# Norms whose sums and factors are columns, spread over the partitions by small matmuls

## The chip, the cores and the metric

The kernel runs on one core of one Trainium2 chip. The metric is the time of one execution in microseconds (us) of device time. The core has five engines with a queue each: TensorE (PE) for matrix products, VectorE (DVE), ScalarE (ACT), GpSimd (POOL) and SyncE (SP), which here issues most of the transfers. They run side by side and wait for each other through semaphores.

## What is computed

Two transformer layers in float32 on 512 tokens of width 1024. The parts that the change touches lie in the first layer: the layer norm inside its convolution branch, the root mean square norm ahead of the second half (norm 2, whose result is multiplied by the query weights of the expert lookup), and the first top-16 searches of that lookup.

```python
def layernorm(x, g, b):
    mu = jnp.mean(xf, axis=-1, keepdims=True)
    var = jnp.mean(jnp.square(xf - mu), axis=-1, keepdims=True)
    y = (xf - mu) * lax.rsqrt(var + EPS) * g + b

def conformer_conv(u, lw):
    ...
    g = layernorm(g + lw['conv_b'], lw['conv_ln_g'], lw['conv_ln_b'])
    return jax.nn.silu(g) @ lw['w_conv_o']

# first_block
xs = xs + g1 * token_mixer(hx, lw, rope, k_c, v_c)
hx = modulate(rmsnorm(xs, norm2_g[l]), sh2, sc2)      # norm 2
xs = xs + g2 * peer_ffn(hx, lw)

# peer_ffn, per chunk of 128 tokens
q = (xc @ wq).reshape(PEER_CHUNK, PEER_HEADS, 2, PEER_HALF)
s = jnp.einsum('thpd,hpnd->thpn', q, keys)
s_top, i_top = lax.top_k(s, PEER_TOPK)                # 16 of 128, per head and half
best_s, best_pos = lax.top_k(cand_s, PEER_TOPK)
```

## The kernel before

**Layout.** Activations lie with the features on the 128 partitions and the 512 tokens along the free axis: a tensor of width 1024 is 8 tiles (`KT`) of 128x512. The mean over the features of a token is then a sum over partitions and tiles.

**Panels.** The weights come as panels of 128x1024, one for each tile of outputs. SP loads a panel into the ring `raw` (4 slots). ACT rounds it to `whi` (`hi`, L936; type fp32r), DVE makes the rest `wlo = raw - whi` (`lo`, L1398), each in a ring of 2 slots (`SPLIT`), and PE multiplies 8 times three products, `whi` with the high part of the input, `whi` with its low part, `wlo` with its high part (L466 to L468; 24 products of 512 columns, "a panel"). The inputs are such pairs as well: `a_hi`/`a_lo` and `b_hi`/`b_lo`. `hi(g)` waits until panel g - 2 is used up, `lo(g)` for `hi(g)`, and the panel for `lo(g)`. Each engine's order is written out by hand in the code: every engine has a block, and an instruction waits for all those ahead of it on its engine.

**The layer norm of the convolution.** `conv` holds the 8 tiles of the convolution. PE runs gate panel 0, waits for the last tap of the convolution, and multiplies the 128x128 matrix `ones` with the 8 tiles into one bank (L739): every partition then has the sum of each token, 128x512. These products are plain float32, and the profile shows each as 2 records. Gate panels 1 and 2 follow. DVE scales the sum to the mean `nt[0]` (L1714), takes `wlo` of gate panel 2, and subtracts the mean from the 8 tiles (L1718). ACT squares them (L1154) into the 2 buffers of `sq`, PE sums the squares with `ones` in the same way (L745), ACT takes the root (L1161), and DVE the reciprocal of the 128x512 in `rstd` (L1724). Gate panels 3 to 7 follow on PE. For each tile k, DVE multiplies with the factor (L1731, `nt`), ACT applies silu with gain and shift into `sq` (L1144, `conv_act`) and rounds it to `b_hi` (L1146), and DVE makes `b_lo` (L1736). Between them ACT takes the gate panels' sigmoids (L1138) and splits (L936), and DVE the `wlo` of the panels. Sigmoid, silu and root need other tables: a table load stands in front of each change. After the last `b_lo` DVE does one `fold_half` (L1448 and L1451, a part of the modulation sums) and `lo(CO)`, and PE starts the first panel of the convolution's output product (`CO`).

**Norm 2.** During the panels `WO`, ACT squares each finished tile of `x` (L955). The squares of tiles 0 to 6 are added up in `rstd` by DVE (L1439). PE sums `rstd` and the last square with `ones` (`norm_total`, L528 and L530) into 128x512, runs `mod2_sums(6)`, which is 4 products of one column (L753), ACT takes the root of 128x512 (`norm_root`, L959), DVE the reciprocal (`norm_rstd`, L1412) and, tile by tile, `nt` (L1429) and `b_lo` (L1419), with `b_hi` by ACT (L972). The first query panels start with the first `b_lo` (`two_panels`, L484 to L486).

**Columns that are there already.** The norm of the query heads in attention (`q_stats`, L641) takes the other form of a sum: the tile of 128x128 as the stationary operand and one column of `ones` as the moving one, which leaves the sums of 128 tokens as one column, 128x1.

**Top-16 searches.** For each of 8 heads h, DVE does `axis_tops(h, 0)`, `token_picks(h - 1)`, `axis_tops(h, 1)` and `pair_tops(h)`. In between stand calls of `next_lo()`, each the `wlo` of one more panel. `top16` has one in the middle, after 2 of its 4 searches (`c == C // 2`).

## Time and profile before

| | |
|---|---|
| median of 3 runs | 2592.38 us (2581.48 to 2597.14) |
| the profiled execution, its own time | 2589.2 us |
| its span in the profile | 2587.4 us |
| mean granted clock of PE | 0.982 of full |
| PE busy (matmuls) | 2458.2 us, 95% |
| PE busy (weight loads) | 2078.4 us, 80% |
| DVE busy | 1681.6 us, 65% |
| ACT busy | 928.7 us, 36% |
| POOL busy | 744.2 us, 29% |

The profile counts from the start of the span. The layer norm of the convolution lies between about 450 and 515 us, norm 2 between 609 and 623, the searches of head 1 between 727 and 793. The granted clock is given as a share of 2.4 GHz: 1.00 is 2.4, 0.50 is 1.2 GHz. A weight load overlaps the matmul ahead of it. A matmul's length holds its way through the array: matmuls that follow each other closely start closer together than they are long.

### The profile page before, as it was taken

How to read it: one execution, taken by the hardware profiler on the slowest of the kernel's cores; microseconds unless marked ns; L12 is line 12 of the kernel's file. 1: busy time of each engine (PE TensorE's matmuls, PEld its weight loads, DVE VectorE, ACT ScalarE, POOL GpSimd, SP SyncE). 2: the span in 40 equal slices, each digit the busy share in tenths (PEclk: the TensorE clock that was granted, in tenths of full speed). 3: DMA queues.
4: the chain of work that ended last, by engine and by line, in shares of the span. 5: the costliest groups of instructions: out<-in, count | busy, mean ns of one | idle time of the engine just before them, and what ended most of it. 6: DMA issues, size and time to landing. Idle time of an engine off the chain costs nothing.

```text
span 2587.4 us, 35089 instructions
## 1 busy us (share of the span) xinstructions
PE 2458.2 (95%) x12016; PEld 2078.4 (80%) x12016; DVE 1681.6 (65%) x3142; ACT 928.7 (36%) x1319; POOL 744.2 (29%) x646
## 2 busy tenths in 40 slices
...
GB/s 251 98 74 103 329 41 130 88 200 166 83 118 134 140 133 135 146 145 137 142 145 172 192 218 351 363 363 359 363 363 288 100 39 57 89 94 95 99 95 64
DMA packets 177221, 433.59 MB, mean 168 GB/s; under 512 B 32752, under 2 KB 81904, under 8 KB 176752
## 3 DMA queue, kind: packets, MB, share of 16 engines
...
q8 instruction: 37, 0.61, 0.1%
q14 instruction: 48, 0.39, 0.0%
...
## 4 chain that ended last, share of the span: by engine, by line
PE 80%; DVE 9%; ACT 4%; another core or an unknown queue 3%; issue 2%; DMA 0%; ACTq 0%; SPq 0%; DVEq 0%
PE ps L466 16%; PE ps L468 16%; PE ps L467 16%; PE ps L801 8%; PE ps L803 8%; PE ps L802 8%; DVE wlo L1398 2%; PE ps L712 2%; DVE ar L1451 1%; ACT whi L936 1%; PE ps L696 1%; PE ps L704 1%; PE ps L781 1%; DVE ar L1513 1%
## 5 line engine op out<-in xcount | busy, mean ns | idle before, releaser
L1398 DVE TENSOR_TENSOR wlo<-raw,whi 128x1024 fp32r<-128x1024 f32 x426 | 521.6, 1224 | 623.1 <-ACT whi L936 524.7
L2239 POOL DMA_INDIRECT w_scratch<-ar x384 | 421.5, 1098 | 988.3 <-DVE wlo L1398 878.3
L936 ACT ACTIVATE whi<-raw 128x1024 fp32r<-128x1024 f32 x424 | 449.5, 1060 | 677.0 <-PE ps L803 361.4
L466 PE MATMUL ps<-b_hi,whi 128*128 128x512 f32 x1328 | 523.6, 394 | 27.0 <-DVE wlo L1398 26.6
L468 PE MATMUL ps<-b_hi,wlo 128*128 128x512 f32 x1328 | 520.3, 392 | 1.3 <-issue 1.3
L467 PE MATMUL ps<-b_lo,whi 128*128 128x512 f32 x1328 | 520.0, 392 | 0.3 <-issue 0.3
L801 PE MATMUL ps<-a_hi,whi 128*128 128x384 f32 x1024 | 344.7, 337 | 8.4 <-DVE a_lo L1992 5.2
L803 PE MATMUL ps<-a_hi,wlo 128*128 128x384 f32 x1024 | 343.2, 335 | 0.9 <-issue 0.7
L802 PE MATMUL ps<-a_lo,whi 128*128 128x384 f32 x1024 | 343.5, 335 | 0.6 <-issue 0.6
L466 PE MATMUL ps<-a_hi,whi 128*128 128x512 f32 x816 | 325.5, 399 | 9.0 <-DVE wlo L1398 7.2
L466 PEld LDWEIGHTS ps<-b_hi,whi 128*128 128x128 f32 x1328 | 251.4, 189 | 85.2 <-DVE wlo L1398 32.8
L468 PE MATMUL ps<-a_hi,wlo 128*128 128x512 f32 x816 | 318.6, 390 | 0.0
L467 PE MATMUL ps<-a_lo,whi 128*128 128x512 f32 x816 | 318.5, 390 | 0.0
L468 PEld LDWEIGHTS ps<-b_hi,wlo 128*128 128x128 f32 x1328 | 251.0, 189 | 55.6 <-issue 2.6
L467 PEld LDWEIGHTS ps<-b_lo,whi 128*128 128x128 f32 x1328 | 251.5, 189 | 52.0 <-issue 0.4
L1225 ACT ACTIVATE ar<-ps 128x512 f32<-128x512 f32 x128 | 76.6, 598 | 433.7 <-PE ps L468 346.0
L801 PEld LDWEIGHTS ps<-a_hi,whi 128*128 128x128 f32 x1024 | 192.9, 188 | 11.1 <-DVE a_lo L1992 6.4
L2215 POOL DMA_INDIRECT ar<-panels,ar x128 | 152.8, 1194 | 151.1 <-DVE nt L2008 97.7
L802 PEld LDWEIGHTS ps<-a_lo,whi 128*128 128x128 f32 x1024 | 193.1, 189 | 2.1 <-issue 2.1
L803 PEld LDWEIGHTS ps<-a_hi,wlo 128*128 128x128 f32 x1024 | 193.1, 189 | 1.7 <-issue 1.7
L2222 POOL DMA_INDIRECT ar<-gelu_scratch,ar x128 | 169.4, 1323 | 86.8 <-DMA gelu_scratch<-ar 48.0
L466 PEld LDWEIGHTS ps<-a_hi,whi 128*128 128x128 f32 x816 | 153.7, 188 | 46.9 <-DVE wlo L1398 10.5
(265 smaller groups left out, 2996.2 us busy)
## 6 DMA issues: line engine op xcount, KB each, us to landing
...
gelu_scratch<-ar ACTq DMA_DIRECT2D x128, 256.0 KB
...
ar<-w_scratch SPq DMA_DIRECT2D x128, 192.0 KB
ar<-gelu_scratch SPq DMA_DIRECT2D x128, 192.0 KB
...
```

Of the source, the lines that this page charges most:

```text
L466: pe.matmul(bank, w_h, hi[:, k, :], start=(k == 0), stop=False)
L467: pe.matmul(bank, w_h, lo[:, k, :], start=False, stop=False)
L468: last = pe.matmul(bank, w_l, hi[:, k, :], start=False, stop=(k == KT - 1))
L801: pe.matmul(ps[:, d, 0:cols], w_h, hi[:, at, 0:cols], start=first, stop=False)
L802: pe.matmul(ps[:, d, 0:cols], w_h, lo[:, at, 0:cols], start=False, stop=False)
L803: end = pe.matmul(ps[:, d, 0:cols], w_l, hi[:, at, 0:cols], start=False, stop=last)
L936: act.activation(whi[:, u % SPLIT, :], raw[:, u % RAW, :], ACT.Copy).then_inc(hi_ready, 1)
L1225: act.activation(ge_slot[:, u, :], ps[:, u, :], ACT.Gelu).then_inc(bank_free, 1)
L1398: dve.tensor_tensor(wlo[:, u % SPLIT, :], raw[:, u % RAW, :], f32(whi[:, u % SPLIT, :]), ALU.subtract).then_inc(lo_ready, 1)
L2215: nc.gpsimd.indirect_dma_start(v_rows[:, s % VS, :], None, v_table, bass.IndirectOffsetOnAxis(vals[:, column(s)].bitcast(U32), 0)).then_in ...
L2222: nc.gpsimd.indirect_dma_start(g_pick[:, s:s + 1], None, gelus_, bass.IndirectOffsetOnAxis(offs[:, column(s)], 0)).then_inc(gpick_in[h % 2 ...
L2239: nc.gpsimd.indirect_dma_start(experts, bass.IndirectOffsetOnAxis(offs[:, k:k + 1], 0), vals[:, k:k + 1], None)\
```

## The change

The line numbers of the rows below are those of each kernel's own file, so the same code has L466 before and L467 in the changed one.

**Layer norm of the convolution.** The two sums are taken as columns: the 128x128 part of the data is the stationary operand, one column of `ones` the moving one, 32 products of one column in place of 8 of 512. Mean and factor are worked out on 128x4 (`mean_col`, `inv_col`). `spread_columns` brings such a 128x4 to all partitions: 4 products of 128 columns, with the column repeated 128 times as stationary and the identity as moving operand, into bank 5. DVE reads mean and factor from that bank. The mean is spread ahead of gate panel 1, the factor behind gate panel 3 (the squares' sum stays behind gate panel 2). The reciprocal moves ahead of `lo(GC + 4)`. The rounding of silu's result to `b_hi` goes from ACT to DVE.

**Norm 2.** The same: 4 and 4 products of one column, root and reciprocal on 128x4 (`root_col`), and a spread into bank 5, from which `nt` is made. `mod2_sums(6)` stands behind the spread.

**Searches.** For head 1 alone, a `next_lo()` stands between `token_picks(0)` and `axis_tops(1, 1)`, and that in the middle of the latter's `top16` is left out.

**Semaphores.** `rope_in`, `keys_in` and `dist_in` become one, `tables_in`, with waits for 16, 32 and 48; the four `mod2_in` become two, of two transfers each.

```diff
@@ PE, layer norm of the convolution
+            def spread_columns(cols):
+                for t in range(TT):
+                    last = pe.matmul(ps[:, 5, t * P:(t + 1) * P], cols[:, t:t + 1].to_broadcast([P, P]), ident, start=True, stop=True)
+                last.then_inc(cv_spread, 1)
+
             for k in range(KT):
-                last = pe.matmul(ps[:, 4, :], ones, conv[:, k, :], start=(k == 0), stop=(k == KT - 1))
+                for t in range(TT):
+                    last = pe.matmul(ps[:, 4, t:t + 1], conv[:, k, t * P:(t + 1) * P], ones[:, 0:1], start=(k == t == 0), stop=(k == KT - 1 and t == TT - 1))
             last.then_inc(cv_sum, 1)
+            pe.wait_ge(cv_mu, 1)
+            spread_columns(mean_col)
             gate_panel(1)
             gate_panel(2)
             for k in range(KT):
                 pe.wait_ge(cv_sq, k + 1)
-                pe.matmul(ps[:, 5, :], ones, sq[:, k % 2, :], start=(k == 0), stop=(k == KT - 1)).then_inc(cv_used, 1)
-            for k in range(3, KT):
+                for t in range(TT):
+                    last = pe.matmul(ps[:, 4, t:t + 1], sq[:, k % 2, t * P:(t + 1) * P], ones[:, 0:1], start=(k == t == 0), stop=(k == KT - 1 and t == TT - 1))
+                last.then_inc(cv_used, 1)
+            gate_panel(3)
+            pe.wait_ge(cv_rstd, 1)
+            spread_columns(inv_col)
+            for k in range(4, KT):
                 gate_panel(k)
@@ PE, norm 2
-            norm_total(2, rstd[:, :])
+            pe.wait_ge(sq_used, 3 * KT - 1)
+            for t in range(TT):
+                pe.matmul(ps[:, 4, t:t + 1], rstd[:, t * P:(t + 1) * P], ones[:, 0:1], start=(t == 0), stop=False)
+            pe.wait_ge(sq_ready, 3 * KT)
+            for t in range(TT):
+                last = pe.matmul(ps[:, 4, t:t + 1], sq[:, (KT - 1) % 2, t * P:(t + 1) * P], ones[:, 0:1], start=False, stop=(t == TT - 1))
+            last.then_inc(sq_used, 1)
+            pe.wait_ge(rstd_ready, 3)
+            for t in range(TT):
+                last = pe.matmul(ps[:, 5, t * P:(t + 1) * P], root_col[:, t:t + 1].to_broadcast([P, P]), ident, start=True, stop=True)
+            last.then_inc(root_out, 1)
             pe.wait_ge(mod_done, 4)
             mod2_sums(6)
@@ ACT
                 act.activation(sq[:, k % 2, :], nt[:, k % 2, :], ACT.Silu, bias=col("ln_b", k), scale=col("ln_g", k)).then_inc(cv_act, 1)
-                act.wait_ge(cv_act, k + 1)
-                act.activation(b_hi[:, k, :], sq[:, k % 2, :], ACT.Copy).then_inc(cv_hi, 1)
...
-            act.activation(rstd[:, :], ps[:, 5, :], ACT.Sqrt, bias=EPS, scale=1.0 / D).then_inc(cv_rt, 1)
+            act.activation(inv_col, ps[:, 4, 0:TT], ACT.Sqrt, bias=EPS, scale=1.0 / D).then_inc(cv_rt, 1)
...
-            norm_root(2, rstd[:, :])
+            act.wait_ge(sq_used, 3 * KT)
+            act.activation(root_col, ps[:, 4, 0:TT], ACT.Sqrt, bias=EPS, scale=1.0 / D).then_inc(rt_ready, 1)
@@ DVE
             dve.wait_ge(cv_sum, 1)
-            dve.tensor_scalar(nt[:, 0, :], ps[:, 4, :], 1.0 / D, None, ALU.mult).then_inc(cv_mu, 1)
+            dve.tensor_scalar(mean_col, ps[:, 4, 0:TT], 1.0 / D, None, ALU.mult).then_inc(cv_mu, 1)
             lo(GC + 2, 2)
-            dve.wait_ge(cv_mu, 1)
+            dve.wait_ge(cv_spread, 1)
             for k in range(KT):
-                dve.tensor_tensor(conv[:, k, :], conv[:, k, :], nt[:, 0, :], ALU.subtract).then_inc(cv_xc, 1)
+                dve.tensor_tensor(conv[:, k, :], conv[:, k, :], ps[:, 5, :], ALU.subtract).then_inc(cv_xc, 1)
             fold_half(0, 0)
             lo(GC + 3, 3)
             fold_half(0, 1)
+            dve.wait_ge(cv_rt, 1)
+            dve.reciprocal(inv_col, inv_col).then_inc(cv_rstd, 1)
             lo(GC + 4, 0)
-            dve.wait_ge(cv_rt, 1)
-            dve.reciprocal(rstd[:, :], rstd[:, :]).then_inc(cv_rstd, 1)
-            dve.wait_ge(cv_rstd, 1)
+            dve.wait_ge(cv_spread, 2)
             dve.wait_ge(cv_xc, KT)
...
-                    dve.tensor_tensor(nt[:, k % 2, :], conv[:, k, :], rstd[:, :], ALU.mult).then_inc(cv_t, 1)
+                    dve.tensor_tensor(nt[:, k % 2, :], conv[:, k, :], ps[:, 5, :], ALU.mult).then_inc(cv_t, 1)
                 if k % 3 == 1:
                     lo(GC + 5 + k // 3, 1 + k // 3)
                 if k:
+                    dve.wait_ge(cv_act, k)
+                    dve.tensor_copy(b_hi[:, k - 1, :], sq[:, (k - 1) % 2, :]).then_inc(cv_hi, 1)
                     dve.wait_ge(cv_hi, k)
...
-            norm_rstd(2)
-            norm_apply(2, x, ..., b_hi, b_lo, middle=lambda: lo(WQ + 1, 1))
+            norm_rstd(2, root_col)
+            dve.wait_ge(root_out, 1)
+            norm_apply(2, x, ..., b_hi, b_lo, r=ps[:, 5, :], middle=lambda: lo(WQ + 1, 1))
...
-                    if c == C // 2:
+                    if c == C // 2 and not low_ahead[0]:
                         next_lo()
...
+                if h == 1:
+                    next_lo()
+                low_ahead[0] = h == 1
                 axis_tops(h, 1)
+                low_ahead[0] = False
```

PE between gate panels 0 and 1, before. L466 to L468 are the three products of a panel, `ar` is the arena in which `conv` lies, `sm` holds `ones` and `ident`, `ps` is PSUM.

```order
L468 MATMUL ps<-a_hi,wlo 128x512
L739 MATMUL ps<-ar,sm 128x512 x8
L466 MATMUL ps<-a_hi,whi 128x512
L467 MATMUL ps<-a_lo,whi 128x512
L468 MATMUL ps<-a_hi,wlo 128x512
```

The same place in the changed kernel, where `tiny` holds the 128x4 columns:

```order
L469 MATMUL ps<-a_hi,wlo 128x512
L746 MATMUL ps<-sm,ar 128x1 x32
L741 MATMUL ps<-sm,tiny 128x128 x4
L467 MATMUL ps<-a_hi,whi 128x512
L468 MATMUL ps<-a_lo,whi 128x512
```

Gate panel 1 now stands behind a sum of 32 products and behind the spread, which waits for DVE. A second L741 of 4 products stands between gate panels 3 and 4.

DVE from the fold of the modulation sums to the first tiles of silu, before (`wlo` is a panel's low part, L1448 and L1451 a `fold_half`):

```order
L1451 SCALAR_TENSOR_TENSOR ar<-ar,c_act 128x256 x7
L1398 TENSOR_TENSOR wlo<-raw,whi 128x1024
L1724 RECIPROCAL rstd<-rstd 128x512
L1731 TENSOR_TENSOR nt<-ar,rstd 128x512 x2
L1398 TENSOR_TENSOR wlo<-raw,whi 128x1024
L1736 TENSOR_TENSOR b_lo<-sq,b_hi 128x512
L1731 TENSOR_TENSOR nt<-ar,rstd 128x512
L1736 TENSOR_TENSOR b_lo<-sq,b_hi 128x512
```

and in the changed kernel:

```order
L1474 SCALAR_TENSOR_TENSOR ar<-ar,c_act 128x256 x7
L1745 RECIPROCAL tiny<-tiny 128x4
L1421 TENSOR_TENSOR wlo<-raw,whi 128x1024
L1753 TENSOR_TENSOR nt<-ar,ps 128x512 x2
L1421 TENSOR_TENSOR wlo<-raw,whi 128x1024
L1758 CAST b_hi<-sq 128x512
L1760 TENSOR_TENSOR b_lo<-sq,b_hi 128x512
L1753 TENSOR_TENSOR nt<-ar,ps 128x512
L1758 CAST b_hi<-sq 128x512
L1760 TENSOR_TENSOR b_lo<-sq,b_hi 128x512
```

The reciprocal has gone ahead of the `wlo` of gate panel 4 and is 128x4, and a cast stands in front of each `b_lo`.

PE at norm 2, before, from the last product of the panels `WO` to the first query panel:

```order
L468 MATMUL ps<-a_hi,wlo 128x512
L528 MATMUL ps<-rstd,sm 128x512
L530 MATMUL ps<-sq,sm 128x512
L753 MATMUL ps<-sm,ar 128x1 x4
L484 MATMUL ps<-b_hi,whi 128x512
```

and in the changed kernel:

```order
L469 MATMUL ps<-a_hi,wlo 128x512
L781 MATMUL ps<-sm,rstd 128x1 x4
L784 MATMUL ps<-sm,sq 128x1 x4
L788 MATMUL ps<-sm,tiny 128x128 x4
L767 MATMUL ps<-sm,ar 128x1 x4
L485 MATMUL ps<-b_hi,whi 128x512
```

The two wide products are two times four of one column, and the spread L788 has come between them and `mod2_sums(6)` (L753, now L767).

## Rows read from the trace of the kernel before

**Rows 1.** The page, part 4: the chain that ended last, shares by engine

```profile
PE 80%; DVE 9%; ACT 4%; another core or an unknown queue 3%; issue 2%; DMA 0%; ACTq 0%; SPq 0%; DVEq 0%
```

**Rows 2.** Waits of PE, 440 to 640: us in total, times, longest

```profile
PE ps L484 <- DVE b_lo L1419: 5.9, 2, 5.0
PE ps L466 <- DVE wlo L1398: 5.4, 3, 2.8
```

**Rows 3.** Timeline of PE: start, us, line; in brackets idle before, releaser

```profile
453.73 8.80 PE L739 MATMUL ps<-ar,sm 128*128 128x512 f32 x16 [3.26 <-DVE ar L1513]
461.97 0.79 PE L466 MATMUL ps<-a_hi,whi 128*128 128x512 f32 x1
...
473.27 7.60 PE L745 MATMUL ps<-sq,sm 128*128 128x512 f32 x16
480.31 0.79 PE L466 MATMUL ps<-a_hi,whi 128*128 128x512 f32 x1
```

**Rows 4.** Windows: us, busy us of PE, PEld, DVE, ACT, POOL; clock; DMA

```profile
454.10:457.40 3.30, 3.30 (x5) 1.35 (x4) 0.00 (x0) 0.00 (x0) 0.00 (x0) 0.50 0.00 0
457.50:461.50 4.00, 4.00 (x10) 1.71 (x9) 0.00 (x0) 0.00 (x0) 0.00 (x0) 1.00 0.00 0
```

**Rows 5.** Timeline of PE and its weight loads: column sums L753

```profile
511.83 0.95 PE L753 MATMUL ps<-sm,ar 128*128 128x1 f32 x8
...
616.14 1.62 PEld L753 LDWEIGHTS ps<-sm,ar 128*128 128x128 f32 x7 [0.52 <-issue]
```

**Rows 6.** Timeline of PE (one row) and windows, around other column sums

```profile
189.06 1.71 PE L641 MATMUL ps<-sm,sq 128*128 128x1 f32 x8
...
188.00:190.60 2.60, 2.60 (x10) 1.88 (x9) 1.39 (x3) 1.10 (x2) 0.00 (x0) 0.50 0.03 6
190.70:194.40 3.70, 3.70 (x10) 2.93 (x10) 3.56 (x6) 0.00 (x0) 0.00 (x0) 0.50 0.39 142
...
614.50:617.80 3.30, 3.30 (x10) 2.22 (x10) 0.79 (x1) 1.42 (x2) 0.00 (x0) 0.50 0.00 0
628.20:631.40 3.20, 3.20 (x9) 2.50 (x9) 3.11 (x5) 1.53 (x3) 0.00 (x0) 0.50 0.00 0
```

**Rows 7.** Groups of instructions, 486.3 to 514.9: busy us, mean ns, idle before

```profile
L1144 ACT ACTIVATE sq<-nt,sm 128x512 f32<-128x512 f32 x8 | 6.5, 813 | 0.0
...
L1146 ACT ACTIVATE b_hi<-sq 128x512 fp32r<-128x512 f32 x8 | 5.1, 634 | 0.3
```

**Rows 8.** Timelines of ACT, DVE and PE, from gate panel 3 to `CO`

```profile
486.39 0.60 ACT L1138 ACTIVATE ar<-ps 128x512 f32<-128x512 f32 x1 [2.05 <-PE ps L468]
...
489.25 0.82 ACT L1144 ACTIVATE sq<-nt,sm 128x512 f32<-128x512 f32 x1
...
494.89 0.60 ACT L1138 ACTIVATE ar<-ps 128x512 f32<-128x512 f32 x1
...
509.14 0.69 DVE L1736 TENSOR_TENSOR b_lo<-sq,b_hi 128x512 fp32r<-128x512 f32 x1 [0.68 <-ACT b_hi L1146]
...
514.93 0.50 PE L466 MATMUL ps<-b_hi,whi 128*128 128x512 f32 x1 [2.15 <-DVE wlo L1398]
```

**Rows 9.** Timelines at norm 2, and lines of small operations (ns min/median/max)

```profile
613.67 0.63 ACT L955 ACTIVATE sq<-x 128x512 f32<-128x512 f32 x1 [1.48 <-DVE x L1791]
...
617.01 3.35 DVE L1412 RECIPROCAL rstd<-rstd 128x512 f32<-128x512 f32 x1 [3.38 <-ACT rstd L959]
...
L1080 ACT ACTIVATE tiny<-ps x1: 198/198/198, 239.5 to 239.5; 128x32 f32<-128x32 f32 x1
...
L1914 DVE RECIPROCAL ar<-ar x8: 177/178/179, 746.6 to 1283.6; 128x4 f32<-128x4 f32 x8
...
L1510 DVE TENSOR_SCALAR ar<-ar,sm x8: 530/544/548, 61.2 to 372.9; 128x512 f32<-128x512 f32 x8
```

**Rows 10.** Timeline of DVE at the searches of head 1: two `wlo`

```profile
749.87 1.23 DVE L1398 TENSOR_TENSOR wlo<-raw,whi 128x1024 fp32r<-128x1024 f32 x1 [0.47 <-ACT whi L936]
...
755.31 1.23 DVE L1398 TENSOR_TENSOR wlo<-raw,whi 128x1024 fp32r<-128x1024 f32 x1 [2.36 <-ACT whi L936]
```

More of the change, by code:

```diff
@@ L209, in build @@
         bank_free = sem("bank_free")
-        small_in, x_in, ctx_in, rope_in, keys_in, dist_in, out_written = sems(
-            "small_in x_in ctx_in rope_in keys_in dist_in out_written")
+        small_in, x_in, ctx_in, tables_in, out_written = sems("small_in x_in ctx_in tables_in out_written")
         mod_in = [sem(f"mod_in{i}") for i in range(3)]
-        mod2_in = [sem(f"mod2_in{i}") for i in range(4)]
+        mod2_in = [sem(f"mod2_in{i}") for i in range(RAW // 2)]
         c_ready, folds2, summed2, mod_done, half_done, row_ready, cols_done = sems("c_ready folds2 summed2 mod_done half_done row_ready cols_done")
@@ L238, in build @@
             "sc_ready top_ready mx_ready p_ready rs_ready pn_ready pt_ready pt_done pv_ready ohi_ready o_ready")
-        cv_sum, cv_mu, cv_xc, cv_sq, cv_used, cv_rt, cv_rstd, cv_t, cv_act, cv_hi, cv_ready = sems(
-            "cv_sum cv_mu cv_xc cv_sq cv_used cv_rt cv_rstd cv_t cv_act cv_hi cv_ready")
+        cv_sum, cv_mu, cv_xc, cv_sq, cv_used, cv_rt, cv_rstd, cv_t, cv_act, cv_hi, cv_ready, cv_spread = sems(
+            "cv_sum cv_mu cv_xc cv_sq cv_used cv_rt cv_rstd cv_t cv_act cv_hi cv_ready cv_spread")
         mhi_ready, m_ready = sems("mhi_ready m_ready")
@@ L255, in build @@
         wg_in = [sem(f"wg_in{i}") for i in range(4)]
[L257 removed]
+        z_ready, zhi_ready, zlo_ready, y_done, y1_ready, fold_g, fold_s, root_out = sems("z_ready zhi_ready zlo_ready y_done y1_ready fold_g fold_s root_out")
         v2_feat, v2_turned, v2_done = sems("v2_feat v2_turned v2_done")
@@ L265, in build @@
         gs_ready, up_ready, act_done, dhi_ready, dlo_ready, y2_done, out_done = sems("gs_ready up_ready act_done dhi_ready dlo_ready y2_done out_done")
+        mean_col, inv_col = tiny[:, 80:80 + TT], tiny[:, 84:84 + TT]
+        root_col = tiny[:, 0:TT]
         g_pad = area(A_G, KT, GW)
@@ L373, in _ @@
             sp.wait_ge(h_ready, 2 * KT)
-            sp.dma_start(area(A_COS, 2, T), rope_d).then_inc(rope_in, 16)
+            sp.dma_start(area(A_COS, 2, T), rope_d).then_inc(tables_in, 16)
             with sp.Fori(1, (AO + RAW - KV) // 4) as i:
@@ L389, in load_mod2 @@
             def load_mod2(n, slot):
-                sp.dma_start(mod2_ring[:, slot, :], mod2_d[bass.ds(n, 1)].rearrange("a p n -> (a p) n")).then_inc(mod2_in[slot], 16)
+                sp.dma_start(mod2_ring[:, slot, :], mod2_d[bass.ds(n, 1)].rearrange("a p n -> (a p) n")).then_inc(mod2_in[slot // 2], 16)
             sp.wait_ge(o_ready, NH + 2)
@@ L414, in _ @@
             sp.wait_ge(h_ready, 3 * KT)
-            sp.dma_start(keys, keys_d).then_inc(keys_in, 16)
+            sp.dma_start(keys, keys_d).then_inc(tables_in, 16)
             with sp.Fori(1, (EV - WQ) // 4) as i:
@@ L441, in _ @@
             sp.wait_ge(z_ready, NK)
-            sp.dma_start(area(A_DIST, 2, 256), dist_d).then_inc(dist_in, 16)
+            sp.dma_start(area(A_DIST, 2, 256), dist_d).then_inc(tables_in, 16)
             with sp.Fori(0, (PANELS - SW) // 4) as i:
@@ L773, in key_scores @@
                     if isinstance(i, int) and i == v == 0:
-                        pe.wait_ge(keys_in, 16)
+                        pe.wait_ge(tables_in, 32)
                     pe.wait_ge(qk_ready, i * 4 + (v + 1))
@@ L1296, in _ @@
             norm_root(4, rstd1, 6)
-            act.wait_ge(dist_in, 16)
+            act.wait_ge(tables_in, 48)
             for n in range(1, 8):
@@ L1586, in _ @@
             early_taps(6)
-            dve.wait_ge(rope_in, 16)
+            dve.wait_ge(tables_in, 16)
             lo(KV + 3, 3)
@@ L1707, in fold_half @@
                     dve.wait_ge(summed2, 4 * (q - 1))
-                for n in range(2 * pair, 2 * pair + 2):
-                    dve.wait_ge(mod2_in[n % RAW], (q + 1) * 16)
+                dve.wait_ge(mod2_in[half], (q + 1) * 32)
                 at, ring = q % 2 * 4 + 2 * half, 2 * half
```

5 lines of the change are left out of this document (2 added, 3 removed).

## The prediction

> **What bounds the kernel now.** I read the page first: TensorE (PE) is busy 95% of the span and carries 80% of the chain that ended last [rows 1]. So an edit counts where it changes PE's work, its clock, or one of the few waits in which PE stands still. I then asked for PE's waits from 440 to 640 us, which hold the two norms of the change; the largest are two [rows 2], and the timelines place them. 5.4 us are three waits for `wlo`, in front of gate panels 6 and 7 and of the first panel of the convolution's output product, which starts at 514.93 [rows 8]. Of the 5.9 us, 5.0 stand in front of the first query panel, behind norm 2. A third, 3.3 us for the last tap, ends at 453.73 where the mean's sums begin [rows 3].
>
> Three facts carry the working.
>
> *PE's price for column sums.* A sum written wide is 16 records of 512 columns, 6.85 us at full clock (starts 0.43 apart) and 8.24 us in the profiled run, from 453.73 to the next panel at 461.97, because its first 3.7 us ran at half clock [rows 3, 4]. The kernel already has column sums, two records a product: 8 records take 0.95 us at full clock, and at half clock the loads of 7 take 1.62 us [rows 5]. With the last one's own length taken off (0.25 us for a matmul, 0.33 for a load) the step is (0.95 - 0.25) / 7 = 0.10 to 0.11 us warm and (1.62 - 0.33) / 6 = 0.213 cold. A sum of 32 products is 64 records: about 7.0 us warm, 13.6 us cold. PE saves nothing by the columns.
>
> *The clock.* After a standstill it falls to 1.2 GHz, and I look at what brought it back. The wide sum did: granted 0.50 in 454.1 to 457.4, 1.00 right after [rows 4]. Eight column records did not. From 188.0 to 190.6 PE was busy all the time, more than half of it with the columns of L641, at 0.50, and the clock stayed at 0.50 through the following 3.7 us of wide work; from 614.5 to 617.8 PE was busy all the time, half of it with L753, and the clock was still 0.50 in 628.2 to 631.4 [rows 6]. (Between 617.9 and 628 PE had gaps, so the second case is weaker.)
>
> *ACT's chain.* From 486.39 on ACT is the slow one: three tiles of silu 0.81 and copy 0.63, two table loads, a sigmoid and a `whi` split make 8.5 us per three tiles (the sigmoids of gate panels 3 and 4 stand at 486.39 and 494.89) [rows 7, 8]. PE needs 5.45 us a panel (24 records 0.227 apart; the two panels from 461.97 to 473.27 with their start come to 11.3) [rows 3].
>
> **The change, part by part.** All times are of the profiled run.
>
> 1. *Mean (PE L739).* PE starts at 453.73 with the clock about to fall. With columns that do not bring it back the 64 records last 13.3 us, plus a tail of 0.35: DVE has its column at 467.4, not 462.5 (+4.9). (462.5 is 453.73 + 8.80.) If the columns count as wide work does, 8.8 us and DVE at 462.6 (0). Then comes a round trip PE did not have: DVE scales 128x4 (0.18, as L1914 on the same shape [rows 9]), and 4 spreading products, 8 records with a full load each, take the 0.95 us of 8 column records warm, 1.8 cold [rows 5], and no more if their 128 columns pass while the next load runs. Gate panel 1 starts at 469.4 cold, or at 463.7 warm, instead of 461.97: +7.4 or +1.7.
> 2. *Behind it.* Spread and panel are wide again; I let the clock return after 3.7 us as in [rows 4], 1.9 us into gate panel 1, which costs another 0.9. Gate panel 2 ends 8.3 us late (cold case) or 1.7 late (warm case). DVE's eight subtractions wait for `cv_spread` behind `lo(GC+2)`; gate panels 1 and 2, 11 us, cover them, and if reading the mean from PSUM made each slower by a tenth they still do.
> 3. *Squares (PE L745).* Before 7.0 us for 8 tiles, 473.27 to 480.31 [rows 3], paced by the exchange with ACT. By columns the warm pace is the same, 0.86 us of PE a tile. But if columns do not hold the clock, this is a standstill to it. It had fallen by 454.1, 3.6 us after the last wide record ended (453.73 less the idle 3.26) [rows 3, 4]; so 3.8 tiles warm and 4.2 tiles at 1.71: 10.8 us, +3.8. Gate panel 3 then starts cold, half of 3.7 us: +1.85. Sum so far in the cold case: 8.3 + 3.8 + 1.85 = 13.9 us late at the end of gate panel 3, in the warm case 1.7.
> 4. *Factor.* Square root and reciprocal on 128x4 take 0.20 and 0.18 us (L1080, L1914) for 0.60 and 3.35 [rows 9], but the spread stands behind gate panel 3 on PE, so nothing of these 3.6 us is gained: `nt(0)` starts 1.1 us after that panel. ACT's first silu, released there by the sigmoid of panel 3, by `whi` and a table load, moves with the panel: 489.25 plus 13.4 to 13.9, or plus 1.7.
> 5. *Copies from ACT to DVE.* From the first silu to the first output panel before: 514.93 - 489.25 = 25.7 us. After, by DVE's order: silu 0.82; 8 pairs of cast and dependent subtraction at 1.30 (cast 0.61, between L1510's 0.54 and the subtraction's 0.69; subtraction 0.69); 6 `nt` at 0.61; 2 `wlo` at 1.2; two waits of 0.9 for ACT's table loads; then `fold_half(1, 0)` and `lo(CO)` as now, from 509.8 to 514.9 [rows 7 to 9]. Sum 0.8 + 10.4 + 3.7 + 2.4 + 1.8 + 5.1 = 24.2 us, so -1.5; with the cast at 0.54 or 0.69 between -2.1 and -0.9. `lo(GC+4)` now stands behind `cv_rt` on DVE; gate panel 3 covers it, uncovered it would cost 1.2.
>    A sentence of the Trainium skill, "VectorE: DVE Perf Modes" (Mode 2×_2P), says a single-source fp32 copy within SBUF runs at two elements a cycle; by its figures the cast would be an estimated 0.33 us and this part -3.7 instead of -1.5.
> 6. *Norm 2.* The last square is ready at 614.3 and the reciprocal runs from 617.01 to 620.36, with `nt` right behind it [rows 9]. After: 8 column records cold 1.85, root 0.2 (L1080), reciprocal 0.18, spread cold 1.85, four hand-overs of 0.05: 4.3 us behind the square, `nt` at 618.6, -1.8. The first query panel waits for just this, at full value. `mod2_sums(6)` goes behind the spread and lies in the wait. The clock may come back earlier by up to half of 3.4 us; I count 0.8. Part: -2.6, from -1.8 to -3.5.
> 7. *Low part at h = 1.* `wlo` starts at 749.87 when its `whi` is there, now as then; the first half of the top-16 work, which DVE did in the 1.9 us ahead of it, comes behind it. The next `wlo` starts at 755.31 after 2.36 us of idling for its `whi` [rows 10], which takes those 1.9 us up. PE has no wait there. 0; uncovered, the 1.9 us moved.
> 8. *Semaphores.* Merged waits on the same transfers: 0.
>
> **The sum.** Cold case: 13.6 (between 13.4 and 13.9) - 1.5 - 2.6 = +9.5. I take +9, since the fall may come later in the columns than at 454.05 (2 us less) as well as earlier. Warm case: +1.7 - 1.5 - 2.6 = -2.4. The profiled run took 2589.2 us (span 2587.4 and 1.8 around it), 3.2 under the median of three, 2592.4. +9 gives 2598 for the one and 2601 for the other; I say 2600. 1% is 26 us, about what a measurement of this kernel can tell from no change.
>
> **Rivals.**
> - *Columns warm the clock like any product.* For it: PE counts as busy in them. Against: [rows 6]. It gives -2.4: 2587 to 2590, faster than before; it decides from the point at which a column stretch shows 1.00 after 0.50.
>   The Trainium skill ("TensorE: Matmul & The Clock Gate", Part 1) says the warm-up is a budget of time and not a number of products, which is this rival; its Part 4 says of transposes that they do not count as busy the same way, which leans to mine. By the first the sum would be -2.4, by the second +9.
> - *The chain of ACT and DVE swallows the delay.* PE idles 5.4 us there anyway [rows 2]. For it: these waits. Against: the chain starts from gate panel 3 and moves with it. If the first silu could start on time, only - 1.5 - 2.6 would be left: 2585 to 2588.
> - *DVE becomes the bound* through 8 casts and their waits: +2 to +3 over my sum, 2603.
> - *The moved low part stalls PE* once, 1.9 us: the row of 755.31 speaks against it.
>
> **Chances.** Cold case 0.72, warm case 0.18, swallowed delay 0.04, DVE or a stall on top 0.06. The cold case spans 5.5 to 13 us by where the clock falls: 2595 to 2606. With the warm case, and 2 us of scatter, the range is 2587 to 2608. Faster by over 1% 0.01, slower by over 1% 0.02, within 1% 0.97: no case reaches 26 us.
>
> **What would show it.** L746 (mean) at about 13.6 us with a clock of 0.50 to its end, against 8.8; gate panel 1 near 469; L755 (squares) near 10.8 us against 7.0 with the clock falling inside it; the first output panel near 527 against 515; reciprocals of 0.18 us; norm 2's first `nt` 4.3 us behind its last square against 6.1; no PE wait near 750. A mean's sum that gets to 1.00, or squares that keep it to their end, makes the prediction wrong.

## The result, and the profile after

The changed kernel takes 2597.57 us, median of 42 runs (2587.3 to 2613.13); the kernel before takes 2592.6, median of 42 (2578.72 to 2600.63). The ratio is 1.0023, with a 95% interval from 1.0013 to 1.0033: a loss of 6.0 us (3.4 to 8.6), which is clear of noise and far under 1%. The forecast was 2600, with a range of 2587 to 2608.

The profiled execution of the changed kernel has a span of 2608.0 us against 2587.4. That is 20.6 us, far more than the medians differ. The first 700 us explain 8.5 of it; where the rest lies is said at the end of the part on the prediction's steps. So the readings below go by places early in the program, and by distances between two of them, since the mean's sums also start up to 4 us apart in these kernels (449.8 to 453.7).

The timeline of PE in the changed kernel, from the mean to the key scores (start, us, line; in brackets idle before and releaser):

```profile
453.72 13.40 PE L746 MATMUL ps<-sm,ar 128*128 128x1 f32 x64 [3.23 <-DVE ar L1536]
...
467.38 2.08 PE L741 MATMUL ps<-sm,tiny 128*128 128x128 f32 x8 [0.25 <-DVE tiny L1736]
469.11 0.77 PE L467 MATMUL ps<-a_hi,whi 128*128 128x512 f32 x1
...
481.08 10.36 PE L755 MATMUL ps<-sm,sq 128*128 128x1 f32 x64
...
491.31 0.77 PE L467 MATMUL ps<-a_hi,whi 128*128 128x512 f32 x1
...
525.11 0.50 PE L467 MATMUL ps<-b_hi,whi 128*128 128x512 f32 x1 [1.63 <-DVE wlo L1421]
...
622.92 1.87 PE L781 MATMUL ps<-sm,rstd 128*128 128x1 f32 x8 [3.52 <-DVE rstd L1462]
624.65 1.84 PE L784 MATMUL ps<-sm,sq 128*128 128x1 f32 x8
626.97 2.07 PE L788 MATMUL ps<-sm,tiny 128*128 128x128 f32 x8 [0.47 <-DVE tiny L1435]
...
647.20 1.16 PE L805 MATMUL ps<-ar 128*128 128x128 f32 x8 [0.86 <-DMA ar<-keys]
```

The mean's 64 column records take 13.4 us, from 453.72 to 467.1, where the wide sum took 8.80 [rows 3]. The spread starts at 467.38, and gate panel 1 at 469.11, 7.1 us later than before. The squares take 10.2 us from their start to gate panel 3, against 7.0. The first output panel is at 525.11, 10.2 us later than in [rows 8]. Both sums follow the clock. The windows of the same stretch (length, busy us of PE, PEld, DVE, ACT, POOL, then granted clock, DMA share and GB/s):

```profile
454.20:457.40 3.20, 3.20 (x17) 3.20 (x17) 0.00 (x0) 0.00 (x0) 0.00 (x0) 0.50 0.00 0
457.50:461.50 4.00, 4.00 (x21) 4.00 (x20) 0.00 (x0) 0.00 (x0) 0.00 (x0) 0.50 0.00 0
461.60:471.20 9.60, 9.35 (x39) 8.87 (x40) 2.57 (x5) 1.54 (x2) 0.00 (x0) 0.50 0.01 4
471.30:474.30 3.00, 3.00 (x15) 2.46 (x14) 3.00 (x6) 0.00 (x0) 0.00 (x0) 1.00 0.47 158
```

In [rows 4] the second of these stretches stood at 1.00. Here the clock stays at 0.50, 1.2 GHz, until 471.2, two microseconds into the wide products of gate panel 1. It fell again during the squares, at 484.9, 3.8 us after the last product of 12 us of wide panels without a wait, and came back at 495.1:

```profile
481.10:484.80 3.70, 3.70 (x35) 3.70 (x33) 2.48 (x6) 1.89 (x3) 0.00 (x0) 1.00 0.93 355
485.00:494.90 9.90, 9.90 (x40) 9.13 (x40) 1.29 (x2) 5.91 (x8) 0.00 (x0) 0.50 0.12 32
495.20:498.20 3.00, 3.00 (x15) 2.45 (x14) 0.00 (x0) 0.00 (x0) 0.00 (x0) 1.00 1.00 381
```

ACT and DVE, timelines of the same kernel:

```profile
491.50 0.17 ACT L1183 ACTIVATE tiny<-ps 128x4 f32<-128x4 f32 x1
...
498.84 0.60 ACT L1162 ACTIVATE ar<-ps 128x512 f32<-128x512 f32 x1 [5.86 <-PE ps L469]
...
501.70 0.82 ACT L1168 ACTIVATE sq<-nt,sm 128x512 f32<-128x512 f32 x1
...
623.56 0.63 ACT L979 ACTIVATE sq<-x 128x512 f32<-128x512 f32 x1 [1.48 <-DVE x L1815]
...
467.16 0.16 DVE L1736 TENSOR_SCALAR tiny<-ps 128x4 f32<-128x4 f32 x1 [13.80 <-PE ps L746]
...
491.70 0.18 DVE L1745 RECIPROCAL tiny<-tiny 128x4 f32<-128x4 f32 x1 [7.94 <-ACT tiny L1183]
...
499.73 1.28 DVE L1753 TENSOR_TENSOR nt<-ar,ps 128x512 f32<-128x512 f32 x2 [6.74 <-PE ps L741]
...
626.73 0.18 DVE L1435 RECIPROCAL tiny<-tiny 128x4 f32<-128x4 f32 x1 [3.21 <-ACT tiny L1226]
629.13 1.41 DVE L1452 SCALAR_TENSOR_TENSOR nt<-x,gs,ps 128x512 f32<-128x512 f32 x2 [2.22 <-PE ps L788]
```

The reciprocal has shrunk from 3.35 us to 0.18, as the change meant it to, and the result then lies idle: DVE waits 6.74 us for the spread, which stands behind gate panel 3 on PE. The sigmoid of that panel, at 498.84, is 12.45 us later than in [rows 8], and the first silu (501.70) is late by the same 12.45. From the silu to the first output panel it is 23.4 us, against 25.7 before: 2.3 are given back.

### The profile page after: what moved, and what is told of

The parts are those of the page before. It is cut to its first block, busy times and chain, and to the rows that moved or that the text cites. A ratio compares the mean times of both kernels' runs of the same rounds, so it can differ in the third digit from the quotient of the medians.

```text
span 2608.0 us, 35343 instructions
## 1 busy us (share of the span) xinstructions
PE 2481.3 (95%) x12148; PEld 2110.9 (81%) x12148; DVE 1678.4 (64%) x3150; ACT 921.1 (35%) x1311; POOL 736.9 (28%) x646
## 4 chain that ended last, share of the span: by engine, by line
PE 82%; DVE 9%; another core or an unknown queue 3%; ACT 3%; issue 2%; DMA 1%; ACTq 0%; SPq 0%; DVEq 0%
PE ps L467 16%; PE ps L469 16%; PE ps L468 16%; PE ps L825 8%; PE ps L827 8%; PE ps L826 8%; DVE wlo L1421 2%; PE ps L713 2%; DVE ar L1474 1%; PE ps L697 1%; ACT whi L960 1%; PE ps L705 1%; PE ps L805 1%; DVE ar L1536 1%
## 5 line engine op out<-in xcount | busy, mean ns | idle before, releaser
L467 PE MATMUL ps<-b_hi,whi 128*128 128x512 f32 x1328 | 525.1, 395 | 27.1 <-DVE wlo L1421 26.4
L468 PE MATMUL ps<-b_lo,whi 128*128 128x512 f32 x1328 | 521.1, 392 | 0.3 <-issue 0.3
L467 PE MATMUL ps<-a_hi,whi 128*128 128x512 f32 x816 | 326.7, 400 | 6.5 <-DVE wlo L1421 4.8
L467 PEld LDWEIGHTS ps<-b_hi,whi 128*128 128x128 f32 x1328 | 251.9, 190 | 86.8 <-DVE wlo L1421 33.9
L468 PE MATMUL ps<-a_lo,whi 128*128 128x512 f32 x816 | 320.0, 392 | 0.0
L468 PEld LDWEIGHTS ps<-b_lo,whi 128*128 128x128 f32 x1328 | 252.3, 190 | 53.3 <-issue 1.4
L825 PEld LDWEIGHTS ps<-a_hi,whi 128*128 128x128 f32 x1024 | 193.9, 189 | 13.9 <-DVE a_lo L2021 10.3
L467 PEld LDWEIGHTS ps<-a_hi,whi 128*128 128x128 f32 x816 | 155.0, 190 | 43.5 <-DVE wlo L1421 7.5
```

The source lines that it names most:

```text
L467: pe.matmul(bank, w_h, hi[:, k, :], start=(k == 0), stop=False)
L468: pe.matmul(bank, w_h, lo[:, k, :], start=False, stop=False)
L825: pe.matmul(ps[:, d, 0:cols], w_h, hi[:, at, 0:cols], start=first, stop=False)
```

## The experiments

Ten kernels ran besides the two. All ten have the merged semaphores of the change. Each was read at the same four places, by PE's timeline: M, the first product of the mean (453.72 above); C, the first output panel (525.11); N, the first product of norm 2's total (622.92); K, the first key score (647.20). For the kernel before, M and C stand in [rows 3, 8], and these are N and K:

```profile
613.03 1.12 PE L528 MATMUL ps<-rstd,sm 128*128 128x512 f32 x2 [3.59 <-DVE rstd L1439]
...
638.76 1.05 PE L781 MATMUL ps<-ar 128*128 128x128 f32 x8
```

| kernel | M to C | C to N | N to K | M to K, less before's | timed ratio (95%) | in us |
|---|---|---|---|---|---|---|
| before | 61.20 | 98.10 | 25.73 | 0 | | |
| the change | 71.39 | 97.81 | 24.28 | +8.45 | 1.0023 (1.0013 to 1.0033) | +6.0 |
| conv_only | 73.65 | 96.16 | 25.72 | +10.50 | 1.0025 (1.0003 to 1.0048) | +6.5 |
| norm2_only | 61.75 | 96.11 | 24.30 | -2.87 | 1.0001 (0.9983 to 1.0019) | +0.3 |
| cast_only | 58.98 | 96.47 | 26.22 | -3.36 | 1.0001 (0.9979 to 1.0023) | +0.3 |
| low_only | 60.97 | 97.77 | 25.72 | -0.57 | one run, 2589.4 us | |
| sums_wide | 57.23 | 96.14 | 24.00 | -7.66 | 0.9973 (0.9952 to 0.9994) | -7.0 |
| cols128 | 60.73 | 97.75 | 23.97 | -2.58 | 0.9980 (0.9958 to 1.0002) | -5.2 |
| spread_early | 72.67 | 96.12 | 24.14 | +7.90 | one run, 2601.5 us | |
| mean_thrice | 97.05 | 97.82 | 23.41 | +33.25 | 1.0141 (1.0109 to 1.0173) | +36.5 |
| wide_best | 58.94 | 96.14 | 23.99 | -5.96 | 0.9991 (0.9972 to 1.0010) | -2.3 |
| wide_best_low_back | 58.95 | 96.15 | 23.97 | -5.96 | 0.9973 (0.9948 to 0.9998) | -7.0 |

The starts are those of one profiled execution of each kernel. Where the clock does the same, a difference of two starts repeats to some tenths in this table (58.94, 58.95 and 58.98 for the same edit), while a timed ratio is uncertain by 3 to 8 us to either side. So the mechanisms are decided by the columns with starts, and the timed column tells whether a lead or a delay lives on to the end. Between C and N none of these kernels changed anything, and still that column has two values, near 97.9 and near 96.2: more on that below.

### One column or 128: cols128

```diff
-pe.matmul(ps[:, 4, t:t + 1], conv[:, k, t * P:(t + 1) * P], ones[:, 0:1], ...)
+pe.matmul(ps[:, 4, t * P:(t + 1) * P], conv[:, k, t * P:(t + 1) * P], ones, ...)
-dve.tensor_scalar(mean_col, ps[:, 4, 0:TT], 1.0 / D, None, ALU.mult)
+dve.tensor_scalar(mean_col, ps[:, 4, 0:TT * P:P], 1.0 / D, None, ALU.mult)
```

(and likewise for the squares, the two tiles of norm 2 and both square roots.)

> The change with one size changed: each product of the sums of the convolution norm and of norm 2 passes 128 equal columns of ones where the change passes one (as many products, as many loads, the same tiles; 128 times the multiply work), and DVE and ACT read every 128th column of the result. Theory (what leaves the clock at 1.2 GHz is that the products have one column, not how many products, loads or waits there are): granted clock 0.50 for some 3.5 us from 454.1 and 1.00 after it, the mean's 64 records in 8.8 to 9.5 us, gate panel 1 at 464.5 against 469.11, squares near 8 us with the clock up, first output panel near 515 against 525.1; total 9 to 11 us below the change, ratio to the kernel before 0.998 to 1.000. Rival (any stretch of small products with a load each stays at 0.50, or the fall is a matter of the standstill alone): the row of the mean 13.4 us or more, clock 0.50 for 17 us, ratio 1.002 or above.

Measured, the timeline of PE and windows:

```profile
452.98 9.01 PE L746 MATMUL ps<-sm,ar 128*128 128x128 f32 x64 [3.23 <-DVE ar L1536]
462.25 1.16 PE L741 MATMUL ps<-sm,tiny 128*128 128x128 f32 x8 [0.26 <-DVE tiny L1736]
...
474.16 7.76 PE L755 MATMUL ps<-sm,sq 128*128 128x128 f32 x64
```

```profile
453.40:456.60 3.20, 3.20 (x17) 3.20 (x16) 0.00 (x0) 0.00 (x0) 0.00 (x0) 0.50 0.00 0
456.80:461.90 5.10, 5.10 (x47) 5.00 (x45) 0.00 (x0) 0.00 (x0) 0.00 (x0) 1.00 0.00 0
```

As many products, as many loads, the same standstill ahead of them; 128 times the columns, and the sum is 4.4 us *shorter*. The clock is back after the first stretch, and over the squares (7.76 us) it stays at 1.00. C comes 10.7 us sooner than in the change. So it is the single column that leaves PE's clock at 1.2 GHz here, and not the number of products, the loads or the wait. The rival expected the same 13.4 us and is refuted. No kernel had a width between 1 and 128 columns, so where between them the behaviour turns is open. The time is 11.2 us below the change's (-5.2 against +6.0 to the kernel before, uncertain by 5.7 and 2.6).

cols128 also shows what the change would cost if its clock came back: M to C is 60.73, against 58.98 for wide sums with the same copies on DVE (cast_only). That is 1.75 us, and the prediction's warm case had +1.7.

### More of the same: mean_thrice

```diff
-for k in range(KT):
+for k in [*range(KT)] * 3:
     for t in range(TT):
         last = pe.matmul(ps[:, 4, t:t + 1], conv[:, k, ...], ones[:, 0:1], ...)
```

> The change with the 64 column products of the mean issued three times in a row (each pass starts its sums anew, so the last one counts and the output is unchanged): 128 records more. Theory (one-column products never bring the clock back, however many follow each other, and a delay of PE there reaches the end undiminished): granted clock 0.50 from about 454 over all three passes, PE's row 3 x 13.3 = 40 us, first output panel 26.7 us later after the mean's start than the change's 71.4, total +26 to +27 us to the change, 32 to 35 to the kernel before, ratio 1.0125 to 1.0135. Rival A (the clock comes back once the stretch is long enough): row of 27 to 33 us with 1.00 in its second half. Rival B (the expert stages behind 1450 us wait for transfers and absorb part of any delay): the clock as in the theory, but a total of less than 20 us above the change, ratio below 1.010.

```profile
452.90:490.60 37.70, 37.53 (x177) 37.44 (x176) 0.13 (x1) 0.07 (x1) 0.00 (x0) 0.50 0.00 0
494.00:497.00 3.00, 3.00 (x14) 2.45 (x14) 3.00 (x6) 0.00 (x0) 0.00 (x0) 1.00 0.57 180
```

PE is busy in 37.5 of 37.7 us and the clock stands at 0.50 all the time; it returns in the wide products behind. The row lasts 39.4 us (451.00 to 490.4), and M to C grows by 25.7 us over the change. Rival A is refuted. The end moves by 36.5 us to the kernel before (28 to 45), for 33.25 at K, and by 30.5 to the change, where rival B allowed less than 20. An early delay of PE lives on to the end, and rival B is refuted too.

### The parts alone: conv_only, cast_only, norm2_only, low_only

conv_only is the change without its other parts:

```diff
+act.activation(b_hi[:, k, :], sq[:, k % 2, :], ACT.Copy).then_inc(cv_hi, 1)
-dve.tensor_copy(b_hi[:, k - 1, :], sq[:, (k - 1) % 2, :]).then_inc(cv_hi, 1)
...
+norm_total(2, rstd[:, :])
...
-if h == 1:
-    next_lo()
```

> The change without its cast, norm 2 and low part: only the convolution norm's sums, factor and spread by columns (mean column, square root and reciprocal on 128x4); the copies b_hi are ACT's again, norm 2 and the low part as before. Theory (one-column products leave the clock at 1.2 GHz, and PE's lateness goes through undiminished): L-row of the mean 13.4 us at a granted clock of 0.50, squares 10.4, sigmoid of gate panel 3 at 498.8 (+12.4 against 486.39), the first output panel +12.4 against 514.93 (525.1 in the change, so 527.3 here), total +12 us, ratio 1.0047. Rival (PE's 5.4 us of waits in front of gate panels 6, 7 and the output product swallow part of the delay): first output panel +7 to +8 and a total of +7, ratio 1.0027; then the cast would have brought nothing.

Measured, timelines of PE and ACT:

```profile
450.85 13.17 PE L746 MATMUL ps<-sm,ar 128*128 128x1 f32 x64 [3.23 <-DVE ar L1527]
...
498.85 0.81 ACT L1158 ACTIVATE sq<-nt,sm 128x512 f32<-128x512 f32 x1
...
524.50 0.50 PE L467 MATMUL ps<-b_hi,whi 128*128 128x512 f32 x1 [0.55 <-DVE wlo L1412]
```

From M, the first silu is 12.5 us later than before and C 12.45. The rival, by which the waits swallow part of it, expected +7 to +8 at C and is refuted there. The timed loss is 6.5 us (0.8 to 12.4): its middle is nearer the rival's 7 than the 12 that I expected, and the interval holds both. At K the delay is 10.5, since C to N is one of the short ones.

cast_only has `dve.tensor_copy` in the place of ACT's copy and, but for the semaphores, nothing else:

> The kernel before with the eight copies b_hi moved from ACT to DVE and nothing else (both norms wide, low part as before). Theory (ACT is the slow one of this chain, and DVE makes each copy in 0.42 us): from the first silu to the first gate or output panel that waits for it 23.4 us against 25.7, PE's waits in front of gate panel 7 and the output product 2.3 us shorter together, total -2 us, ratio 0.9992 (from 0.9983 to 1.0002 by where the clock falls). Rival (a large part of the 7.6 us gained at the key scores by the kernel with wide sums, DVE casts and columns in norm 2 came from this edit, not from the clock): first output panel 4 us or more earlier after the mean's start than before's 61.2 us, ratio 0.998 or less.

```profile
453.35 8.80 PE L745 MATMUL ps<-ar,sm 128*128 128x512 f32 x16 [3.23 <-DVE ar L1517]
...
504.16 0.50 PE L467 MATMUL ps<-a_hi,whi 128*128 128x512 f32 x1 [1.81 <-DVE wlo L1402]
...
512.33 0.50 PE L467 MATMUL ps<-b_hi,whi 128*128 128x512 f32 x1
```

M to C is 2.22 us shorter, where the change has 12.45 - 10.19 = 2.26 of it. The two agree, and the rival (4 us or more) is refuted. The run as a whole shows none of it, 1.0001 (0.9979 to 1.0023), which allows -3.4 as well as +3.

norm2_only:

> The kernel before with norm 2 alone by columns (sum of two tiles, square root and reciprocal on 128x4, spread by 8 records). Theory (it shortens the chain behind the last square and gives part of the cold stretch back): nt 1.1 us earlier behind the last square (4.9 against 6.1 us), PE's last record of the first query panel's sums 2.5 us earlier than 638.08, of which up to 1 us goes back into a wait for the keys' transfer; total -1.5 to -2.5 us, ratio 0.9992. Rival (the new wait of 0.86 us in front of the key scores and the cold clock give all of it back): first key scores at 638.8 as before, ratio 1.0000.

N to K is 24.30 us against 25.73: norm 2 by columns is worth 1.43, and 1.45 in the change. `nt` starts 4.94 us behind the last square, as expected (before 6.10). Behind it I expected too much: the 2.5 us at the end of the query panel came out as 1.4, so the total of -1.5 to -2.5 was a little too large too. The rival, key scores no earlier than before, is refuted at N to K; the ratio, 1.0001 (0.9983 to 1.0019), is the rival's and doesn't tell 1.4 us from nothing.

low_only:

> The kernel before with the moved low part at h = 1 alone (and the merged semaphores). Theory (nothing waits there): wlo keeps its distance of 5.4 us from the one before and the one behind, DVE's idle 2.4 us before the later one shrinks or moves, PE has no wait between the key scores and 800 us, and PE's position from the mean's start to the end of the key products is within 0.5 us of before's 277.4 apart from the clock. Rival: a PE wait of 1 to 2 us for a wlo near 750 to 760 us.

M to K is 0.6 us shorter, of which 0.23 lies ahead of C and 0.33 in C to N, so ahead of the moved part; from K to the last key product PE takes the same time to 0.04 us. Timeline of DVE:

```profile
745.39 1.23 DVE L1404 TENSOR_TENSOR wlo<-raw,whi 128x1024 fp32r<-128x1024 f32 x1 [2.43 <-ACT whi L942]
...
750.83 1.23 DVE L1404 TENSOR_TENSOR wlo<-raw,whi 128x1024 fp32r<-128x1024 f32 x1 [0.51 <-ACT whi L942]
```

The two `wlo` stay 5.44 us apart, as in [rows 10], and the idle time has moved from the second to the first. Behind the first key score neither this kernel nor the change has a PE wait up to 800 us. The moved part and the merged semaphores cost and bring nothing that these places show.

### The convolution norm back to wide sums: sums_wide, wide_best, wide_best_low_back

```diff
-    for t in range(TT):
-        last = pe.matmul(ps[:, 4, t:t + 1], conv[:, k, t * P:(t + 1) * P], ones[:, 0:1], ...)
-pe.wait_ge(cv_mu, 1)
-spread_columns(mean_col)
+    last = pe.matmul(ps[:, 4, :], ones, conv[:, k, :], ...)
```

(and the squares, square root and reciprocal as before; casts on DVE, norm 2 by columns.) wide_best has norm 2's sums by 128 columns, and wide_best_low_back also has the low part in its old place.

> The change with the mean, the squares, the square root and the reciprocal of the convolution norm taken back to 512-column products; casts on DVE, norm 2 by columns and the low part stay. Theory (all of the loss sits in the columns of the convolution norm): the mean's row 8.8 us with the clock at 1.00 from 457.5, first output panel at 512.6 (514.93 less 2.3), first key scores 3.5 us before 638.76, total -3.5 us, ratio 0.9986 to the kernel before, 9 us below the change. Rival (the cast gains only because DVE no longer does the 3.35 us reciprocal, and eight more DVE instructions behind it make DVE the bound): first output panel at 515 or later, ratio 1.0000 or above.

> Wide sums for the convolution norm, casts on DVE, norm 2 by products of 128 columns with square root and reciprocal on 128x4, low part as in the change. Theory (each part then keeps the clock and its gain): first output panel 58 to 60 us after the mean's start (before 61.2), from norm 2's first product to the key scores 24.0 us against 25.7, key scores -4 to -7 us, total -4 to -7 us, ratio 0.9975. Rival (what the early parts gain is lost again in the stages after 731 us, which wait for transfers): ratio 1.000 at key scores 4 us or more early.

> Wide sums for the convolution norm, casts on DVE, norm 2 by 128-column products, and the low part of h = 1 back in its old place: the combination of the parts that gained, without the one that is held to be worth nothing. Theory (the low part costs and brings nothing; the other three give 1.7 in the wait ahead of the output product or 2.3 with it, 1.7 by norm 2, and the rest of the lead at the key scores is where the clock falls): key scores 4 to 7.7 us early, ratio 0.997 to 0.9991 as the two kernels of this kind before it (0.9973, 0.9991). Rival (the moved low part itself is what keeps these two from more, by way of a later top-k): ratio 0.996 or less.

All three have M to C shorter by 2.3 us, as the cast alone, and sums_wide by another 1.7. Those 1.7 are luck, as its timeline and windows show:

```profile
450.68 7.10 PE L745 MATMUL ps<-ar,sm 128*128 128x512 f32 x16 [3.23 <-DVE ar L1528]
...
447.50:450.60 3.10, 0.00 (x0) 0.00 (x0) 2.82 (x5) 0.00 (x0) 0.00 (x0) 1.00 0.02 8
450.70:457.50 6.80, 6.80 (x17) 3.09 (x17) 0.00 (x0) 0.00 (x0) 0.00 (x0) 1.00 0.00 0
```

The same standstill, 3.23 us, and the clock did not fall at all: the sum takes 7.10 us instead of 8.80. sums_wide was expected 3.5 us early at the key scores and was 7.7 early; the luck is 1.7 of the difference and the short C to N nearly all the rest. For norm 2 the number of columns makes no difference that shows: N to K is 23.99 and 23.97 with 128 columns, and 24.00 in sums_wide with one.

The times are 0.9973, 0.9991 and 0.9973, a mean of -5.4 us, which fits 6.0 to 7.7 at K. All three intervals lie below the change's. Two of them end just below 1, so two of these kernels beat the kernel before, narrowly. Within their intervals they cannot be told from each other. That leaves both rivals without a verdict from the times: that wide_best loses its lead again later (its interval, 0.9972 to 1.0010, holds 1.000), and that the moved low part costs something (the 0.996 of that rival lies in 0.9948 to 0.9998). Up to K, wide_best and wide_best_low_back agree to 0.02 us at every place.

### The factor's spread earlier: spread_early

```diff
+pe.wait_ge(cv_rstd, 1)
+spread_columns(inv_col)
 gate_panel(3)
-pe.wait_ge(cv_rstd, 1)
-spread_columns(inv_col)
```

> The change with the factor spread ahead of gate panel 3 instead of behind it. Theory (PE is what the chain waits for, so nothing is gained by an early factor): nt(0) starts 4 us or more earlier relative to the mean's start (after 46.0), but PE waits 0.5 to 1 us for the reciprocal and spreads at 1.2 GHz (2.08 us against 1.05), so sigmoid(3) and the first silu come 2 to 3 us later than 48.0 after the mean's start, and the first output panel 1 to 3 us later than 71.4. Rival (the 6.7 us in which DVE waits for this spread are on the path): first output panel 2 us or more earlier than 71.4.

Timelines of DVE and ACT:

```profile
491.38 1.28 DVE L1753 TENSOR_TENSOR nt<-ar,ps 128x512 f32<-128x512 f32 x2 [1.05 <-PE ps L741]
499.30 1.23 DVE L1421 TENSOR_TENSOR wlo<-raw,whi 128x1024 fp32r<-128x1024 f32 x1 [6.64 <-ACT whi L960]
...
500.58 1.52 ACT L1168 ACTIVATE sq<-nt,sm 128x512 f32<-128x512 f32 x2
```

`nt(0)` starts 40.1 us after M (451.32) instead of 46.0, and DVE's 6.7 us of idle time have only moved behind it, to the wait for the next `whi`. The first silu still comes 1.3 us later (49.3 against 48.0), because it waits for gate panel 3 and that panel for the spread, and C comes 1.3 later (72.67). The direction is the theory's, the size less than the 2 to 3 us it gave for the silu. The rival is refuted: the wait was not on the path.

### Two values of C to N

No kernel changed anything between C and N, but the distance is 97.75 to 98.10 in five kernels and 96.11 to 96.47 in seven. The clock is at 0.50 for a while in both, near C. Windows of the kernel before and of cast_only:

```profile
515.60:518.80 3.20, 3.20 (x9) 2.52 (x8) 2.98 (x8) 0.00 (x0) 0.00 (x0) 0.50 0.85 298
```

```profile
504.90:508.20 3.30, 3.30 (x10) 2.54 (x9) 3.05 (x7) 3.27 (x5) 0.00 (x0) 0.50 0.46 159
```

Before, the cold stretch lies behind C (514.93) and costs 1.7 us there. In cast_only it lies in gate panel 7, ahead of C at 512.33, and takes up what PE would otherwise have waited there for `wlo`: C has no wait left, and C to N is free of the 1.7 us. All seven have it in gate panel 7; in conv_only 0.55 us of the wait are left, and in norm2_only the stretch lasts 6 us and delays C by 0.55. So a lead at C of 2.2 us came to 3.4 at K in cast_only, with nothing of the edit in the difference. Why the clock falls at one place in five kernels and at the other in seven was not tried.

## Why the prediction was right, by its own steps

**Step 1, the mean: right.** The row takes 13.4 us for 13.6; DVE's column at 467.16 for 467.4; gate panel 1 at 469.11 for 469.4. The step rested on reading an absence: column records behind which the clock had not come back [rows 6]. cols128 shows the cause it only argued. The Trainium skill, "TensorE: Matmul & The Clock Gate" (Part 1), calls the warm-up a time budget and no count of matmuls; by that the row would have been 8.8 us, and mean_thrice shows 37.5 busy us without a return, so for one-column products the measurement decides against it. The Trainium skill's Part 4 on the same page says of transposes that they don't count as busy the same way; it says nothing of one-column products, and the traces show of them what it says of transposes.

**Step 2, the clock behind it: right, a little high.** The clock came back 3.8 us after the spread began (3.7 forecast), and the squares started 7.8 us late for 8.3.

**Step 3, squares and gate panel 3: mechanism right, size too large.** The clock fell 3.8 us into the squares, for 3.6 forecast. From their start to the panel they took 10.23 us and the wide ones 7.04, so they cost 3.2 us more instead of 3.8. The picture was right here and the sum wrong: at 0.86 us a tile, 3.6 us hold 4.2 tiles and leave 3.8, not the other way round, and 4.2 x 0.86 + 3.8 x 1.71 is 10.1 us, close to what was measured. (Even as written, 3.8 x 0.86 + 4.2 x 1.71 is 10.45 and not 10.8.) The cold part of gate panel 3 cost 1.45 (7.53 us from its start to its sigmoid, for 6.08) instead of 1.85. The sum is 7.8 + 3.2 + 1.45 = 12.45 for 13.9. Of all steps these two terms and norm 2 missed most.

**Step 4, the factor: right.** Nothing gained, and spread_early shows that an earlier spread gains nothing either.

**Step 5, the copies: right, a little low.** -2.26 us for -1.5. The term that was mis-sized is the cast:

```profile
L1758 DVE CAST b_hi<-sq x8: 420/422/428, 502.5 to 518.9; 128x512 fp32r<-128x512 f32 x8
```

0.42 us, below my bounds of 0.54 and 0.69. The prediction's estimate for it by the Trainium skill, "VectorE: DVE Perf Modes" (Mode 2×_2P), was 0.33, which was nearer for the cast, though the -3.7 that it made of this step was further off than -1.5. That page of the Trainium skill names a copy within SBUF as one of the ops that run at two elements a cycle, and 0.42 us against 0.69 for the two-operand subtraction agrees in kind. Eight casts 0.19 us shorter are 1.5 us, of which 0.8 reached the path by the difference of the two sums; 0.4 of the rest went into DVE's waits for silu, 2.2 us where I had counted 1.8.

**Step 6, norm 2: right in kind, too large.** `nt` starts 4.94 us behind the last square instead of 4.3 (before 6.1), so 1.2 us earlier for 1.8. The columns of `rstd` (L781, 1.87 us at 1.2 GHz) were still running when the last square was ready (624.19), so L784 started 0.46 late, and the spread took 2.07 instead of 1.85. I had forgotten the first sum, which stands in front of the second. At K it is worth -1.45, for -2.6 forecast: of the 0.8 that I counted for the clock 0.3 are left. PE could not have used more of it in the change, since the first key score waited 0.86 us for the keys' transfer.

**Steps 7 and 8, the low part and the semaphores: right.** low_only, which has both, shows nothing.

**The sum.** 12.45 - 2.26 - 0.29 (C to N) - 1.45 = +8.45 at the key scores, for +9.5. The 0.29 are the clock's and belong to no step. The runs say +6.0, with 3.4 to 8.6, so 8.45 is just inside, and I can't show that anything is lost behind K. mean_thrice speaks against a loss (36.5 for 33.25). That the forecast of 2600 came within 3 us of the median is in part luck: the misses cancel in part (the convolution's delay was 1.2 us less than the 13.6 of the sum and the copies gave 0.8 more, while norm 2 gave 1.2 less), and single runs of one kernel scatter over 20 us and more.

**The rivals.** "Columns warm the clock" is refuted by the row of 0.50 over the mean. "The chain swallows the delay" is refuted by conv_only: the silu and C are both 12.5 us late, with nothing taken up between them, since the chain moved with gate panel 3. "DVE becomes the bound" did not happen: ahead of the casts DVE still waits 2.2 us for ACT's silu. "The low part stalls PE" did not happen.

**The 12 us left in the profiled execution.** From M the change is 8.45 late at the key scores, 12.0 at the first product of the experts near 1470, and 17.7 at 2020. The waits of PE from 1450 to 2035, of the change and of conv_only (us in total, times, longest):

```profile
PE ps L825 <- DVE a_lo L2021: 9.2, 3, 4.3
```

```profile
PE ps L815 <- DVE a_lo L2006: 1.4, 2, 1.2
```

The kernel before has 5.2 us of this wait, norm2_only 6.7, cols128 9.3. conv_only, which was 12.2 us late at 1470, was 1.1 us behind at the end. These sizes follow no edit, and with one profile of each kernel I take them for scatter; that is not shown. What sets them was not tried.
